# Encoder layer on one core: when two tiles of x and the small tables are loaded, against the modulation's weights and w_in

## The chip, the cores and the metric

One core of one Trainium2 chip. The metric is the device time of one execution in microseconds (us), the median of three runs for the kernel before. The core has TensorE (PE; PEld is its weight load), VectorE (DVE), ScalarE (ACT), GpSimd (POOL) and SyncE (SP), and 16 DMA engines that carry what SP, ACT and POOL issue.

## The reference

One encoder layer over two sequences, 256 prompt tokens and 1024 sample tokens, of width 1024, all in float32. What matters here is its beginning:

```python
mod = jax.nn.silu(c) @ w_ada + b_ada
sh1, sc1, g1, sh2, sc2, g2 = split(mod, 6)
u = _layer_norm(x) * (1 + sc1) + sh1
h = u @ w_in
```

`c` is one conditioning vector per sequence. From `h` come the queries, keys, values and latents of two attention groups (grouped-query attention with rotary positions, and multi-head latent attention), then follow the output projection, a layer norm, a SwiGLU feed-forward part and a last layer norm.

## The kernel before

The 1280 tokens are 10 tiles of 128 rows (tiles 0 and 1 are the prompt). To keep float32 accuracy, each operand of the large products is split into a high and a low part, and three matmuls (lines 239 to 241) make one product. The stages follow one another: `modulation`, `projections`, `attention`, `output`, `gate_up`, `down`. The first two share the first 60 us, and only they are touched.

`modulation` (L245) needs the first 2048 columns of `w_ada`, 8 MB, in eight chunks of 1024 KB, one for each eighth of the sum (`load_w_ada`, L274). `multiply` (L278) makes the product: for each chunk j it waits for that chunk and does four matmuls of 512 columns into four strips of one bank (eight MATMUL rows in the trace, as each is done in two passes), and counts `mod_done`. `add_bias` (L292, VectorE), four transposes (L289) and `columns` (L939, VectorE) make the two factors per column that scale and shift x. The buffer of `w_ada` is then used again: POOL loads `w_in` into it in eight pieces of 592 KB (then `w_uq` and `w_ukv`), the first of them when `mod_done` is 6 (`AHEAD`, L324), never more than four under way (L326). ScalarE splits each piece into its high part (`split_hi`, L298, which counts `hi_done`), VectorE makes the low part (`split_lo`, L303, `lo_done`).

`projections` (L343) runs tile by tile in `TURNS`. For a tile t: SP loads x into `xt[:, t % 2]` (`load_x`, which waits until `x_hat` of tile t - 2 has been made); VectorE takes its moments (`moments`, L930, which waits for the load), ScalarE the root (`root_x`, L673), VectorE makes `x_hat` (L949); TensorE transposes it (L565, called at L629); ScalarE scales and shifts it to `u_t` (L772) and rounds it to `u_hi` (L785); VectorE makes `u_lo` (L1052); TensorE multiplies with `w_in` (`h_first`, L578, for tile 0, piece by piece as `lo_done` rises; `h_bank`, L568, for the others); ScalarE copies h out (L684). The norms, rotary positions and latents of a tile follow in the next turns; they need the tables (`rope`, `inv_n`, four gains), for which VectorE waits at L1045, in turn 2.

Each engine works through its own list in order. Those that matter for the change:

- SP (L479): before this list, two short loads of `c` (L315). Then x tiles 0 and 1, the eight chunks of `w_ada`, six loads of tables, `load_x(2)`, and in the turns `load_x(n + 3)` and the stores.
- VectorE (L916): `moments(0)`, `moments(1)` (L936, L937), then `x_hat(0)`, `x_hat(1)`, `add_bias`, `columns`, `split_lo` of piece 0, and in turn 0 `u_lo` of tile 0, `split_lo` of pieces 1 to 7, `moments(2)`; in turn 1 `u_lo` of tile 1, `x_hat(2)`, the last three `split_lo`, `moments(3)`.
- ScalarE (L666): `root_x(0)`, `root_x(1)`, `split_hi` of piece 0 (L759), then, when the columns are there (L764), `u_t` and `u_hi` of tile 0, `split_hi` of pieces 1 to 7, `u_t` and `u_hi` of tile 1, `root_x(2)`, the copies of h.
- TensorE (L623): the transposes of tile 0 (which wait for its `x_hat`, L627), then `multiply` (L631), the transposes of tile 1, `h_first`.
- POOL (L317): three short fills, the identity's load, and then the pieces as told above.

```python
        moments(0)                     # VectorE, L936
        moments(1)
...
        x_hat(0)                       # VectorE, L1032
        x_hat(1)
        k.add_bias(dve)
...
                pe.wait_ge(xhat_ready, n + 1)     # TensorE, L627
                for g in range(2):
                    transposes(n, g, ...)
            if n == 0:
                k.multiply(pe)
```

Of the kernel before, what the change touches and what calls it, by code (L numbers as in the profile page):

```python
# [29 lines left out]
KT = D // P  # L30
# [24 lines left out]
def rows(ap, n=P):  # L55

    return ap.rearrange("(t p) m -> p t m", p=n)
# [118 lines left out]
def load_first_head(k, eng):  # L176

    (q_hi, q_lo), (k_hi, k_lo) = k.qa_t, k.ka_t
    (qa, qb), (ka, kb) = k.qs, k.ks
    head = lambda x: x[0:DA, 0:EARLY_TILES * P]  # L180
    cols = slice(0, EARLY_TILES * P)
    approx = [(qa[0][0:DA, cols], head(q_hi)), (qa[0][DA:P, cols], head(q_lo)), (ka[0][0:DA, cols], head(k_hi)), (ka[0][DA:P, cols], head(k_hi))]
    exact = [(qb[0][0:DA, cols], head(q_hi)), (kb[0][0:DA, cols], head(k_lo))]
    for jobs, done in ((approx, k.first_in[0]), (exact, k.first_in[1])):
        for dst, src in jobs:
            eng.dma_start(dst.bitcast(F32), src).then_inc(done, 16)


def copy_first_head(k, eng, t, q_hi, q_lo, k_hi, k_lo):

    (qa, qb), (ka, kb) = k.qs, k.ks
    cols = slice(t * P, (t + 1) * P)
    head = lambda x: x[0:DA, 0, :]
    approx = [(qa[0][0:DA, cols], head(q_hi)), (qa[0][DA:P, cols], head(q_lo)), (ka[0][0:DA, cols], head(k_hi)), (ka[0][DA:P, cols], head(k_hi))]
    exact = [(qb[0][0:DA, cols], head(q_hi)), (kb[0][0:DA, cols], head(k_lo))]
    for jobs, done in ((approx, k.first_in[0]), (exact, k.first_in[1])):
        for dst, src in jobs:
            eng.dma_start(dst.bitcast(F32), src.bitcast(F32)).then_inc(done, 16)


def load_second_head(k, eng):

    (q_hi, q_lo), (qa, qb) = k.qa_t, k.qs
    head = lambda x: x[DA:2 * DA, :]
    for dst, src in [(qa[1][0:DA, :], head(q_hi)), (qa[1][DA:P, :], head(q_lo)), (qb[1][0:DA, :], head(q_hi))]:
        eng.dma_start(dst.bitcast(F32), src).then_inc(k.second_in, 16)
# [23 lines left out]
def xrow(k, t):  # L230

    if t < NTP:
        return k.i["x_prompt"][0, t * P:(t + 1) * P, :]
    return k.i["x_sample"][0, (t - NTP) * P:(t - NTP + 1) * P, :]
# [10 lines left out]
def modulation(k, stage, block):  # L245
# [15 lines left out]
    hi_done, lo_done = k.sem("w_hi_done"), k.sem("w_lo_done")  # L261


    pieces = [(rows(k.i["w_in"][0])[:, j, :], wa[:, j, 0:W_IN], k.win[0][:, j, :], k.win[1][:, j, :]) for j in range(KT)]
# [2 lines left out]
    raw_in = [k.kept_sem(f"raw_in{m}") for m in range(4)]  # L267
    AHEAD = KT - 2

    k.lo_done, k.pieces = lo_done, len(pieces)  # L270
    k.ident_in, k.eps_ready = ident_in, k.sem("eps_ready")
    k.wada = k.i["w_ada"][0].rearrange("(p j) n -> p j n", j=KT)

# [69 lines left out]
def projections(k, stage, block):  # L343
# [11 lines left out]
    xt = early("x_tile", [P, 2, D])  # L355
# [36 lines left out]
    def mla_tr(t):  # L392

        if t < NT - 2:
            return qm_tr[:, :, :], qm_trh[:, :, :], kn_tr[:, :, :], kn_trh[:, :, :]
        if t == NT - 2:
            return (u_raw[0:DM, 1, :, :], u_raw[0:DM, 3, :, :].bitcast(F32R),
                    xh[:, 1, 512:].rearrange("p (h c) -> p h c", h=4), u_raw[:, 2, 4:8, :].bitcast(F32R))
        return (xt[0:DM, 0, :].rearrange("p (h c) -> p h c", h=HM), xt[0:DM, 1, :].rearrange("p (h c) -> p h c", h=HM).bitcast(F32R),
                xh[:, 0, 0:512].rearrange("p (h c) -> p h c", h=4), xh[:, 0, 512:].rearrange("p (h c) -> p h c", h=4).bitcast(F32R))  # L400

    def gqa_tr(t):

        if t < NT - 2:
            return q_tr[:, :, :], q_trh[:, :, :], k_tr[:, :, :], k_trh[:, :, :]
        if t == NT - 2:
            return u_raw[:, 0, 0:4, :], u_raw[:, 0, 4:8, :].bitcast(F32R), u_raw[:, 2, 0:2, :], u_raw[:, 2, 2:4, :].bitcast(F32R)
        return (uf[:, 0:4, :], uf[:, 4:8, :].bitcast(F32R),
                xh[:, 1, 0:256].rearrange("p (b c) -> p b c", b=2), xh[:, 1, 256:512].rearrange("p (b c) -> p b c", b=2).bitcast(F32R))

    x_in = [k.sem(f"pj_x_in{s}") for s in range(2)]
    tabs_in, modp = k.sem("tabs_in"), k.sem("mod_plus_one")
    var_ready, std_ready, xhat_ready = k.sem("pj_var"), k.sem("pj_std"), k.sem("pj_xhat")
# [14 lines left out]
    def tcols(t):  # L428
        return slice(t * P, (t + 1) * P)
# [24 lines left out]
    def grouped_stored(eng):  # L454

        eng.wait_ge(out_q, 32 * (NT - 1))
        eng.wait_ge(out_k, 64 * (NT - 1))
        eng.wait_ge(k.last_out, 16 * 6)
        eng.wait_ge(k.first_in[0], 192)
        eng.wait_ge(k.first_in[1], 96)  # L460
# [11 lines left out]
    def grouped(t):  # L472

        q, qh, kt, kh = gqa_tr(t)
        jobs = [(rows(d)[:, :, tcols(t)], x) for d, x in zip(k.qa_t, (qh.bitcast(F32), q))]
        jobs += [(d[:, tcols(t)], x) for d, x in zip(k.ka_t, (kh[:, 0, :].bitcast(F32), kt[:, 0, :]))]
        return jobs + [(d[:, tcols(t)], x) for d, x in zip(k.kr_t, (kh[0:ROPE, 1, :].bitcast(F32), kt[0:ROPE, 1, :]))]

    @block.sync  # L479
    def _(sp):  # L480
        for t in range(2):
            sp.dma_start(xt[:, t, :], xrow(k, t)).then_inc(x_in[t], 16)
        k.load_w_ada(sp)
        sp.dma_start(tab[:, :, :], rows(k.i["rope"])).then_inc(tabs_in, 16)
        sp.dma_start(inv_n[:, :], k.i["inv_n"].partition_broadcast(P)).then_inc(tabs_in, 16)
        for m, g in enumerate(("gqa_q_norm", "gqa_k_norm")):
            sp.dma_start(gain_qk[:, m, :], k.i[g][0, :].partition_broadcast(P)).then_inc(tabs_in, 16)
        sp.dma_start(gain_lat[:, 0:RQ], k.i["mla_q_norm"][0, :].partition_broadcast(P)).then_inc(tabs_in, 16)
        sp.dma_start(gain_lat[:, RQ:], k.i["mla_kv_norm"][0, :].partition_broadcast(P)).then_inc(tabs_in, 16)

        def load_x(t):
            sp.wait_ge(xhat_ready, t - 1)
            sp.dma_start(xt[:, t % 2, :], xrow(k, t)).then_inc(x_in[t % 2], 16)

        load_x(2)
        def store(dst, src, done):

            for d, x in zip(dst, src):
                sp.dma_start(d, x).then_inc(done, 16)

        def store_va(t):
            sp.wait_ge(va_lo, t + 1)
            store([d[tcols(t), :] for d in k.va], [x[:, :].bitcast(F32) for x in va_s], out_v)

        def store_grouped(t):
            jobs = grouped(t)
            sp.wait_ge(q_lo, t + 1)
            store([d for d, _ in jobs[0:2]], [x for _, x in jobs[0:2]], out_q)
            sp.wait_ge(k_lo, t + 1)
            store([d for d, _ in jobs[2:]], [x for _, x in jobs[2:]], out_k)  # L510

        def store_mla(t):
            q, qh, kn, knh = mla_tr(t)
            sp.wait_ge(qm_lo, t + 1 if t < A else t)
            store([rows(d, DM)[:, :, tcols(t)] for d in k.qm_t], [qh.bitcast(F32), q], out_qm)
            sp.wait_ge(kn_lo, t + 1 if t < A else t)
            store([rows(d)[:, :, tcols(t)] for d in k.kn_t], [knh.bitcast(F32), kn], out_kn)

        def store_vm(t):
            sp.wait_ge(vm_lo, t + 1)  # L520
            store([d[tcols(t), :] for d in k.vm], [x[:, :].bitcast(F32) for x in vm_s], out_vm)

        def copy_tile(t):
            sp.wait_ge(q_lo, t + 1)
            sp.wait_ge(k_lo, t + 1)
            q, qh, kt, kh = gqa_tr(t)
            copy_first_head(k, sp, t, qh, q, kh, kt)

        for n in TURNS:
            if n + 3 < NT:  # L530
                load_x(n + 3)
            if n >= 4:
                store_grouped(n - 4)
            if n >= 5:
                store_mla(n - 5)
            if n >= 2:
                store_va(n - 2)
            if n >= 4:
                store_vm(n - 4)
        store_grouped(A - 1)  # L540
        sp.wait_ge(h_ready, len(BANKS_H) * NT)
        sp.wait_ge(out_q, 32 * EARLY_TILES)
        sp.wait_ge(out_k, 64 * EARLY_TILES)
        load_first_head(k, sp)
        store_vm(A - 1)
        store_mla(A - 2)
        copy_tile(A)
        copy_tile(B)
        store_grouped(A)
        store_va(B)  # L550
        grouped_stored(sp)
        load_second_head(k, sp)
        store_vm(A)
        store_mla(A - 1)
        store_vm(B)
        store_mla(B)
# [2275 lines left out]
```

## Time and profile before

| | |
|---|---|
| median of 3 runs | 1714.36 us (1713.32 to 1715.95) |
| the profiled execution | 1711.78 us |
| its span, first to last instruction | 1710.0 us |
| TensorE (matmul) busy | 1614.0 us, 94% |
| VectorE busy | 1143.0 us, 67% |
| ScalarE busy | 860.8 us, 50% |
| GpSimd busy | 536.9 us, 31% |
| moved by DMA | 266.38 MB, mean 156 GB/s |

The profile is of one execution. Its times count from the start of the span. A row of an engine's order of work gives the start, the length, the engine, the line, the operation with what it writes and reads, how many instructions the row merges, and in brackets the engine's idle time ahead of it with what ended that. SPq rows are SP's issues of transfers; the transfer itself lands later. A group's "to landing" is the time from issue to the last byte. PEclk is TensorE's granted clock as a share of 2.4 GHz.

### The profile page before, as it was taken

Reading aid. Unit: us, or ns where it says so; the run is one execution under the profiler, and the core shown is the slowest. Engines: PE = TensorE matmul, PEld = TensorE weight load, DVE = VectorE, ACT = ScalarE, POOL = GpSimd, SP = SyncE. Lnnn points to the kernel's source line nnn. Section 1 sums busy time; section 2 is a strip of 40 time slices with the busy share of each in tenths; the row PEclk is TensorE's granted clock in tenths of the full one; section 3 lists DMA queues with packets and bytes.
Section 4 is the critical chain, followed back from the end, with each engine's and each line's share of the span. In section 5 each row is a group of like instructions: output and inputs, shape, how many; then the busy total and the mean of one; then the engine's idle time right before and its main releaser. Section 6 shows DMA issues by size and latency. Waiting matters only on the chain.

```text
span 1710.0 us, 24149 instructions
## 1 busy us (share of the span) xinstructions
PE 1614.0 (94%) x8925; PEld 1380.4 (81%) x8925; DVE 1143.0 (67%) x1549; ACT 860.8 (50%) x1473; POOL 536.9 (31%) x541
## 2 busy tenths in 40 slices
PE   4999967999999999999978999999999999999998
PEld 2999964666667777777768999999999998888886
DVE  3899986868867878657775554555455446554698
ACT  3566555757766767766654333333333334544330
POOL 1233345100221211001243564655565554031000
PEclk8999988999999999999989999999999999999999
DMA  9244468646553543153353534543454347855752
GB/s 363 88 120 138 125 183 237 179 129 178 149 116 104 137 109 94 55 177 138 124 169 126 160 117 133 160 138 116 141 160 141 118 151 282 313 170 179 232 193 93
DMA packets 175910, 266.38 MB, mean 156 GB/s; under 512 B 20760, under 2 KB 118552, under 8 KB 172208
## 3 DMA queue, kind: packets, MB, share of 16 engines
q1 hardware_dynamic: 150812, 171.00, 31.3%
q0 software_dynamic: 20016, 75.71, 15.4%
q10 hardware_dynamic: 4964, 18.11, 3.4%
q8 instruction: 72, 1.18, 0.3%
q14 instruction: 46, 0.38, 0.1%
HBM read 177.42 MB, written 86.87 MB: 155 GB/s over the span
## 4 chain that ended last, share of the span: by engine, by line
PE 73%; DVE 14%; ACT 5%; DMA 3%; issue 3%; SPq 1%; POOL 1%; ACTq 0%; DVEq 0%; POOLq 0%
PE pair L239 20%; PE pair L241 19%; PE pair L240 19%; PE pair L1397 4%; PE pair L1342 2%; PE pair L1343 2%; PE pair L1344 2%; DVE max_col L1537 2%; PE pair L1339 1%; PE pair L1340 1%; DMA w_ada_first<-in_w_ada 1%; DVE qk L1000 1%; DVE latents L992 1%; ACT p_f L1473 1%; PE pair L1424 1%
## 5 line engine op out<-in xcount | busy, mean ns | idle before, releaser
L239 PE MATMUL pair<-x_s_hi,gate_up_hi 128*128 128x384 f32 (+1 forms) x704 | 218.2, 310 | 5.2 <-issue 5.2
L241 PE MATMUL pair<-x_s_hi,gate_up_lo 128*128 128x384 f32 (+1 forms) x704 | 218.1, 310 | 0.0
L240 PE MATMUL pair<-x_s_lo,gate_up_hi 128*128 128x384 f32 (+1 forms) x704 | 218.0, 310 | 0.0
L1473 ACT ACTIVATE p_f<-pair 128x1024 f32<-128x1024 f32 (+1 forms) x144 | 140.8, 978 | 132.3 <-PE pair L1344 61.4
L1529 DVE TENSOR_TENSOR p_lo<-p_f,p_hi 128x1024 fp32r<-128x1024 f32 (+1 forms) x144 | 167.2, 1162 | 42.5 <-ACT p_hi L1477 42.0
L1537 DVE TENSOR_REDUCE max_col<-pair 128x1 f32<-128x1024 f32 x128 | 155.6, 1220 | 42.5 <-PE pair L1397 42.4
L2071 DVE TENSOR_TENSOR gate_up_lo<-gate_up_raw,gate_up_hi 128x512 fp32r<-128x512 f32 x86 | 98.5, 1147 | 84.9 <-ACT gate_up_hi L2063 84.7
L239 PE MATMUL pair<-down_hi,hidden_hi 128*128 128x512 f32 x385 | 150.1, 390 | 2.0 <-DVE hidden_a L2411 1.4
L240 PE MATMUL pair<-down_lo,hidden_hi 128*128 128x512 f32 x385 | 149.8, 389 | 0.0
L241 PE MATMUL pair<-down_hi,hidden_lo 128*128 128x512 f32 x385 | 149.8, 389 | 0.0
L1477 ACT ACTIVATE p_hi<-p_f 128x1024 fp32r<-128x1024 f32 (+1 forms) x144 | 145.8, 1013 | 4.6
L239 PEld LDWEIGHTS pair<-x_s_hi,gate_up_hi 128*128 128x128 f32 x704 | 134.0, 190 | 5.8 <-issue 5.8
L240 PEld LDWEIGHTS pair<-x_s_lo,gate_up_hi 128*128 128x128 f32 x704 | 134.2, 191 | 0.0
L241 PEld LDWEIGHTS pair<-x_s_hi,gate_up_lo 128*128 128x128 f32 x704 | 134.1, 190 | 0.0
L239 PE MATMUL pair<-x_even_hi,gate_up_hi 128*128 128x384 f32 (+1 forms) x352 | 110.1, 313 | 8.5 <-POOL gate_up_lo L2071 8.5
L239 PE MATMUL pair<-p_hi,v_hi 128*65 128x512 f32 (+1 forms) x288 | 111.7, 388 | 2.1 <-DVE p_lo L1529 1.3
L241 PE MATMUL pair<-x_even_hi,gate_up_lo 128*128 128x384 f32 (+1 forms) x352 | 110.0, 313 | 0.0
L240 PE MATMUL pair<-x_even_lo,gate_up_hi 128*128 128x384 f32 (+1 forms) x352 | 109.9, 312 | 0.0
L240 PE MATMUL pair<-p_lo,v_hi 128*65 128x512 f32 (+1 forms) x288 | 109.7, 381 | 0.0
L241 PE MATMUL pair<-p_hi,v_lo 128*65 128x512 f32 (+1 forms) x288 | 109.7, 381 | 0.0
L2536 DVE TENSOR_TENSOR hidden_lo<-hidden_f,hidden_hi 128x640 fp32r<-128x640 f32 x77 | 68.7, 892 | 54.7 <-ACT down_hi L2531 54.3
L1397 PE MATMUL pair<-k_a,q_a 128*128 128x512 f32 (+3 forms) x288 | 93.0, 406 | 9.1 <-DVE max_col L1537 7.7
(331 smaller groups left out, 4087.3 us busy)
## 6 DMA issues: line engine op xcount, KB each, us to landing
w_ada_late<-in_w_ada ACTq DMA_DIRECT2D x16, 1024.0 KB, 5.3
hidden_f<-hidden_sums_rows SPq DMA_DIRECT2D x44, 320.0 KB, 3.1
hidden_rows<-hidden_a SPq DMA_DIRECT2D x39, 320.0 KB, 2.4
gate_up_raw<-in_w_gate SPq DMA_DIRECT2D x44, 256.0 KB, 3.7
gate_up_raw<-in_w_up SPq DMA_DIRECT2D x44, 256.0 KB, 4.2
down_blocks<-in_w_down SPq DMA_DIRECT2D x44, 256.0 KB, 4.4
down_sums_rows<-down_blocks POOLq DMA_DIRECT2D x22, 512.0 KB, 3.9
down_f<-down_sums_rows SPq DMA_DIRECT2D x44, 256.0 KB, 3.5
```

What stands on the lines that cost most here:

```text
L239: pe.matmul(out, a[0], b[0], start=start, stop=False, skip_group_check=onto)
L240: pe.matmul(out, a[0], b[1], start=False, stop=False, skip_group_check=onto)
L241: return pe.matmul(out, a[1], b[0], start=False, stop=stop, skip_group_check=onto)
L1342: pe.matmul(dst, ks[0][n][0:DM + 1, kk], qs[0][s][0:DM + 1, q], start=True, stop=False)
L1343: pe.matmul(dst, ks[1][n][0:DM, kk], qs[0][s][0:DM, q], start=False, stop=False)
L1397: mm = pe.matmul(dst, qs[0][s][0:w, q], ks[0][n][0:w, key], start=True, stop=True)
L1473: act.activation(pf[:, c % PS, 0:w], src, ACT.Exp, scale=scale).then_inc(e_done, 1)
L1477: act.activation(ph[0][:, c % PS, 0:w], pf[:, c % PS, 0:w], ACT.Copy).then_inc(p_hi, 1)
L1529: dve.tensor_tensor(ph[1][:, c % PS, 0:w], pf[:, c % PS, 0:w], ph[0][:, c % PS, 0:w], ALU.subtract).then_inc(p_lo, 1)
L1537: dve.reduce_max(mcol[:, NTP + i:NTP + i + 1], a_pair(m)[:, :, :].rearrange("p a b -> p (a b)"), AX.X).then_inc(a_free, 1)
L2071: eng.tensor_tensor(w_op[p][1][:, :, :], source[p], w_op[p][0][:, :, :], ALU.subtract).then_inc(k.w_lo, 1)
L2536: dve.tensor_tensor(k.h_op[m][1][:, :], k.h_raw[m][:, :], k.h_op[m][0][:, :], ALU.subtract)
```

## The change

Tile 1 of x is issued behind the eight chunks of `w_ada` instead of ahead of them. Tile 2 of x is issued next, ahead of the tables instead of behind them, after a new wait until ScalarE has split six pieces of `w_in` (`hi_done` at least 6); the wait for `x_hat` of tile 0 is the one that `load_x(2)` had. The six loads of tables come behind tile 2. Nothing else is changed; `hi_done` is only made known to the second function.

```diff
-    k.lo_done, k.pieces = lo_done, len(pieces)
+    k.hi_done, k.lo_done, k.pieces = hi_done, lo_done, len(pieces)
...
     @block.sync
     def _(sp):
-        for t in range(2):
-            sp.dma_start(xt[:, t, :], xrow(k, t)).then_inc(x_in[t], 16)
+        sp.dma_start(xt[:, 0, :], xrow(k, 0)).then_inc(x_in[0], 16)
         k.load_w_ada(sp)
+        sp.dma_start(xt[:, 1, :], xrow(k, 1)).then_inc(x_in[1], 16)
+        sp.wait_ge(k.hi_done, KT - 2)
+        sp.wait_ge(xhat_ready, 1)
+        sp.dma_start(xt[:, 0, :], xrow(k, 2)).then_inc(x_in[0], 16)
         sp.dma_start(tab[:, :, :], rows(k.i["rope"])).then_inc(tabs_in, 16)
         sp.dma_start(inv_n[:, :], k.i["inv_n"].partition_broadcast(P)).then_inc(tabs_in, 16)
...
-        load_x(2)
```

## Rows read from the trace of the kernel before

**Rows 1.** Chain that ended last, in order of time, 0 to 60 us: start, length, what.

```profile
7.30 20.64 DMA w_ada_first<-in_w_ada
27.99 1.98 PE pair L284 x8
...
32.76 2.91 ACT u_t L772 x8
...
38.07 0.69 PE pair L239
...
52.95 0.52 ACT h L684
```

**Rows 2.** SP's issues in order of time, 0 to 130 us.

```profile
2.17 1.21 SPq L482 DMA_DIRECT2D x_tile<-in_x_prompt  x2
3.42 4.33 SPq L276 DMA_DIRECT2D w_ada_first<-in_w_ada  x8
7.79 0.44 SPq L484 DMA_DIRECT2D rope_tables<-in_rope  x1
...
26.25 34.30 SPq L493 DMA_DIRECT2D x_tile<-in_x_sample  x4
```

**Rows 3.** DMA issues, 0 to 60 us: count, KB each, median us from issue to landing.

```profile
w_ada_first<-in_w_in POOLq DMA_DIRECT2D x8, 592.0 KB, 8.5
...
w_ada_first<-in_w_ukv POOLq DMA_DIRECT2D x1, 512.0 KB, 4.1
rope_tables<-in_rope SPq DMA_DIRECT2D x1, 384.0 KB, 21.4
```

**Rows 4.** VectorE's work in order of time, 0 to 13.5 us.

```profile
6.74 1.42 DVE L933 BATCH_NORM_STATS2 x_stats<-x_tile 128x6 f32<-128x512 f32 x2 [6.74 <-DMA x_tile<-in_x_prompt]
...
8.32 1.37 DVE L933 BATCH_NORM_STATS2 x_stats<-x_tile 128x6 f32<-128x512 f32 x2
...
10.30 0.81 DVE L957 TENSOR_SCALAR x_hat<-x_tile,x_mean_var,x_std 128x1024 f32<-128x1024 f32 x1
```

**Rows 5.** TensorE's matmuls in order of time, 11 to 31 us.

```profile
11.26 1.94 PE L565 MATMUL pair<-ident,x_hat 128*128 128x128 f32 x8 [11.26 <-DVE x_hat L957]
13.13 3.45 PE L284 MATMUL pair<-w_ada_first,silu_c 128*32 128x512 f32 x24
...
22.89 1.06 PE L284 MATMUL pair<-w_ada_first,silu_c 128*32 128x512 f32 x8 [1.44 <-DMA w_ada_first<-in_w_ada]
25.38 1.94 PE L284 MATMUL pair<-w_ada_first,silu_c 128*32 128x512 f32 x8 [1.43 <-DMA w_ada_first<-in_w_ada]
27.99 1.93 PE L284 MATMUL pair<-w_ada_first,silu_c 128*32 128x512 f32 x8 [0.68 <-DMA w_ada_first<-in_w_ada]
```

**Rows 6.** Groups by line, TensorE: the second part of the modulation, during attention.

```profile
L1424 PE MATMUL pair<-w_ada_late,silu_c 128*32 128x512 f32 x128 | 14.1, 594 | 1.2 <-DVE max_col L1537 1.2
```

**Rows 7.** Stretches: length, busy time of PE, PEld, DVE, ACT, POOL, PEclk, DMA share, GB/s.

```profile
24.80:38.00 13.20, 7.18 (x28) 2.54 (x28) 3.87 (x8) 6.40 (x12) 3.48 (x8) 0.50 1.05 378
38.00:41.80 3.80, 3.73 (x11) 3.69 (x12) 3.80 (x4) 3.29 (x4) 0.79 (x2) 0.50 1.04 409
...
365.60:372.90 7.30, 7.21 (x65) 2.18 (x66) 0.10 (x2) 0.88 (x2) 0.00 (x0) 1.00 0.01 2
```

**Rows 8.** POOL's work in order of time, 24 to 62 us.

```profile
24.30 2.12 POOL L329 DMA_DIRECT2D w_ada_first<-in_w_in  x4 [22.09 <-PE pair L284]
```

**Rows 9.** ScalarE's work in order of time, 28 to 62 us.

```profile
30.93 1.19 ACT L301 ACTIVATE w_in_hi<-w_ada_first 128x1184 fp32r<-128x1184 f32 x1 [20.68 <-DMA w_ada_first<-in_w_in]
...
36.66 4.51 ACT L301 ACTIVATE w_in_hi<-w_ada_first 128x1184 fp32r<-128x1184 f32 x4
```

**Rows 10.** VectorE's work in order of time, 28 to 62 us.

```profile
37.93 6.59 DVE L306 TENSOR_TENSOR w_in_lo<-w_ada_first,w_in_hi 128x1184 fp32r<-128x1184 f32 x5
...
48.88 1.42 DVE L933 BATCH_NORM_STATS2 x_stats<-x_tile 128x6 f32<-128x512 f32 x2
```

**Rows 11.** DMA issues, 40 to 60 us: a tile alone on the transfers.

```profile
x_tile<-in_x_sample SPq DMA_DIRECT2D x1, 512.0 KB, 3.3
```

## The prediction

> **What bounds the kernel now.** The views were read in this order: the chain of waits, SP's queue in order of time, the DMA issues with their landings, then each engine's own order of work in the first 60 us. The chain of the opening [rows 1] runs through the last chunk of `w_ada` (20.64 us from its issue at 7.30 to its landing), the product with it (27.99), the modulation's columns, the first tile's `u_t` on ScalarE (32.76), its split, and then through TensorE alone, from 38.07 to 52.95, in `h_first`. So whatever moves the end of the modulation's product moves everything behind it. SP issues the two prompt tiles at 2.17, the eight chunks of `w_ada` from 3.42 and the rope table at 7.79 [rows 2]. The rope table, 384 KB, needs 21.4 us to land [rows 3]: 7.79 + 21.4 = 29.2, behind the last chunk of `w_ada`, which landed at 27.94. SP's transfers are served in the order of issue.
>
> VectorE's order decides the rest [rows 4]: moments of tile 0 at 6.74, moments of tile 1 at 8.32, and only then `x_hat` of tile 0 at 10.30. In the code `moments(1)` (L937) stands ahead of `x_hat(0)` (L1032), so tile 0's `x_hat` needs tile 1's load. TensorE transposes that `x_hat` at 11.26 and starts the modulation's product at 13.13 [rows 5], because in its order the transposes (L629) stand ahead of `multiply` (L631). Before, all this lay under the 20 us of waiting for `w_ada`, and the product kept pace with the chunks: the last group of eight matmuls started as its chunk landed.
>
> **Part 1: tile 1 is issued behind `w_ada`.** The queue up to and with tile 1 carries the same bytes as before (two tiles, eight chunks), in another order. It is drained when the last chunk was drained before, so tile 1 lands at about 27.9 instead of 8.3. VectorE waits for it. From the start of tile 1's moments to the first transpose it was 11.26 - 8.32 = 2.9, a little of it a wait for ScalarE's root, which now is long done. First transpose: 27.9 + 2.8 = 30.7. The product starts 13.13 - 11.26 = 1.87 later, at 32.6, with all of `w_ada` present.
>
> The eight chunks land 1.3 us earlier (half of 27.99 - 25.38, since 512 KB less is ahead of them). This gains nothing now: the product is no longer waiting for them.
>
> **Part 2: the product in one piece.** The same 64 matmuls with their operands present exist later in the kernel: 128 of them take 14.1 us [rows 6], so 64 take 7.1 and a group of eight 0.88. The granted clock was 1.00 there [rows 7], the higher of the two levels (2.4 GHz). At the lower one (0.50, 1.2 GHz) a group alone took 1.94 (25.38) against 1.06 (22.89) [rows 5, 7]. The windows view prints 1.00 for the opening, but the three groups from 13.13 took 3.45 us, where three at the high level would take 3 x 0.88 = 2.6 and three at the low level 5.3: TensorE began low and rose on the way, about 3.3 us after its first work. In `h_first` it was low from 38.07 to 41.8 [rows 7], 3.8 us. I take 3.3 to 3.8 us low from 30.7 on; 1.9 of that lie in the transposes (which were low before as well), the other 1.4 to 1.9 cost half of themselves, 0.8. End of the product: 32.6 + 7.1 + 0.8 = 40.5, against 29.97 before. If the clock never rises it is 32.6 + 14.2 = 46.8; that is the upper bound.
>
> **Part 3: POOL's queue of `w_in`.** POOL issues the first piece of `w_in` when six groups of the product are done (L324). That was at 24.30 [rows 8]; it becomes 40.5 - 2 x 0.88 + 0.35 = 39.1 (0.35 is what POOL took after the sixth group's end, 22.89 + 1.06 = 23.95). The transfers stand idle from 27.9 to then. ScalarE has `split_hi(0)` in its order ahead of `u_t` (L759), so the first piece's landing can hold the chain. Before it took 24.30 to 30.93 [rows 8, 9], 6.6 us, behind `w_ada`'s remainder and the tables. Now the queue is empty; the nearest row is `w_ukv`, 512 KB from POOL in 4.1 us [rows 3], at the end of a queue run dry. With 80 KB more, 4.3: landed at 43.4, split (1.19) by 44.6. The columns are ready 32.76 - 29.97 = 2.8 after the product, at 43.3, so the piece is the later one, by 1.3. `u_t` starts at 44.6 instead of 32.76: **+11.8 us**. Bounds: if the piece comes in time, 43.3, or 42.7 with the four bias transposes at the high clock, +10; if it takes 6.6 again, +14.1; with the product low throughout (sixth group at 43.2, columns at 49.6), +16.8.
>
> By the Trainium skill, page "DMA: Bandwidth & Descriptors", section "Anatomy of one DMA — SWDGE (gpsimd) path", a transfer from this queue costs about 2.0 us plus its bytes at 436 GB/s; that would be 2.0 + 1.4 = 3.4 us for the piece, and +10.9 in the sum (an estimate by that page). For `w_ukv` it gives 3.2, where the trace has 4.1.
>
> **Part 4: behind `u_t`.** From `u_t` to `h_first` and through it nothing gets longer. `h_first` starts at 38.07 + 11.8 = 49.9 and is TensorE's own work if the pieces hold out: they land 1.5 us apart (592 of 1024 KB at 2.6 us), the eighth at about 53.7; ScalarE splits pieces 1 to 4 in 4.51 us [rows 9], 1.13 each, so the seventh by 36.66 + 11.8 + 7.9 = 56.4; VectorE needs 6.59 / 5 = 1.32 each from 37.93 + 11.8 on [rows 10], so it is through by 59.0, and TensorE wants the last piece one eighth of `h_first` ahead of its end at 64.8, near 63. The clock at its start I take as before (low, then up): TensorE has almost no work between 41 and 49.9, as it had little before 38. If it is high throughout, that saves half of 3.8, 1.9; if it stays low as much longer, it costs as much.
>
> **Part 5: the new wait and what is queued behind it.** SP now waits for six splits on ScalarE before tile 2, the six table transfers, and tile 3 on. The sixth ends at 36.66 + 11.8 + 5 x 1.13 = 54.1. Tile 2 was issued at 26.25 [rows 2] and was there long before VectorE wanted it at 48.88 [rows 10]; that moment becomes 60.7, or 59.0 as VectorE is less held up by late pieces (both leave what follows no later than in the sum). A tile alone took 3.3 us [rows 11]: landed at 57.4, in time. With 8.5 us, what `w_in` took in a full queue [rows 3], it is 62.6, 2 us late. The tables follow at 0.44 us an issue [rows 2], done by 57.5, and are first wanted behind the copies of h at 52.95 + 11.8 = 64.8. The second new wait, for `x_hat` 1, stood there before and is met soon after the first transpose. Cost taken: 0; bound 2. A small gain is possible as `x_hat` of tile 2 may come earlier; before, it was only just late, and the chain went through ScalarE's copy of h, so I count 0.
>
> **Sum.** +11.8 us, all on the chain; the projections behind are one chain through VectorE and TensorE with every load tied to their progress, so nothing catches up. The profiled execution took 1711.78 (span 1710.0), 2.6 less than the median 1714.36. 1711.78 + 11.8 = 1723.6 for such an execution, 1714.36 + 11.8 = 1726.2 for the median.
>
> **Rivals.** *Not slower:* tile 1 lands early, beside `w_ada` rather than behind it. Then the product still keeps pace with chunks that come 1.3 us sooner: 1713.1, which is within what a measurement of this kernel can tell from no change (0.2%, 3.4 us). It decides if tile 1 lands by about 17: the chain from there, 4.7 to the product and 7.9 for it, then ends at 29.97. For it: nothing but that 16 engines serve one queue. Against it: the rope table's landing [rows 3]. The Trainium skill, same page, section "Queues, rings and completion order", says that completion is not first-in, first-out per issuing engine; no run here shows a tile overtaking eight chunks. Chance 0.04. *The clock stays low:* 1714.36 + 16.8 = 1731.2; against it the rise within 4 us at 13 and at 38. Chance 0.05. *The new wait bites:* tile 2 in 8.5 us, 1728.2; against it the empty queue. Chance 0.06. That the change does not do what it says is excluded by its lines.
>
> **Numbers.** Forecast (+10 to +14): 0.85. The range takes the earliest `u_t` (+10) with `h_first` all high (-1.9), 1722.5, less 1.0 for the spread of the runs shown (1713.32 to 1715.95), up to the low clock, 1731. Only the first rival gives "same" or "faster": faster 0.01, same 0.03, slower 0.96.
>
> **What would show it.** VectorE's second pair of moments near 28 instead of 8.3, waiting for `x_tile`; the first transpose near 31; the product one block of about 8 us; POOL's first `w_in` issue near 39; an idle stretch of the transfers from 28 to 39; `h_first` from about 50. Wrong it is if the second moments start before 17.

## The result and the profile after

The changed kernel took 1725.26 us (median of six runs, 1723.41 to 1727.37) against 1713.84 for the kernel before (six runs): a ratio of 1.0068, 95% interval 1.0055 to 1.0081, or +11.4 us between the medians (+11.7 by the ratio). Forecast were +11.8 (1726.2, range 1721.5 to 1731.0) and "slower". The profiled execution's span went from 1710.0 to 1722.3 us.

The time is lost ahead of 50 us. The chain of waits of the changed kernel, in order of time (start, length, what), against [rows 1]:

```profile
7.17 21.03 DMA x_tile<-in_x_prompt
28.21 0.70 DVE x_stats L935
...
29.95 0.83 DVE x_hat L959
30.92 1.94 PE pair L567 x8
32.86 5.99 PE pair L284 x48
...
39.15 4.00 DMA w_ada_first<-in_w_in
...
44.27 2.90 ACT u_t L774 x8
...
49.55 0.69 PE pair L239
```

The last chunk of `w_ada` has left the chain; in its place stands tile 1 of x, issued at 7.17 and landed 21 us later. Behind it come tile 1's moments, tile 0's `x_hat`, the transposes, the product, and then the first piece of `w_in`, which was not on the chain before.

VectorE and TensorE in order of time, against [rows 4, 5]:

```profile
7.05 1.42 DVE L935 BATCH_NORM_STATS2 x_stats<-x_tile 128x6 f32<-128x512 f32 x2 [7.05 <-DMA x_tile<-in_x_prompt]
...
28.21 1.42 DVE L935 BATCH_NORM_STATS2 x_stats<-x_tile 128x6 f32<-128x512 f32 x2 [19.50 <-DMA x_tile<-in_x_prompt]
...
29.95 0.81 DVE L959 TENSOR_SCALAR x_hat<-x_tile,x_mean_var,x_std 128x1024 f32<-128x1024 f32 x1
...
40.66 0.69 DVE L296 TENSOR_TENSOR mod_chunk<-pair,b_ada_rows 128x512 f32<-128x512 f32 x1 [8.97 <-PE pair L284]
```

```profile
30.92 1.94 PE L567 MATMUL pair<-ident,x_hat 128*128 128x128 f32 x8 [30.92 <-DVE x_hat L959]
32.79 7.72 PE L284 MATMUL pair<-w_ada_first,silu_c 128*32 128x512 f32 x64
```

VectorE sits idle for 19.50 us, nearly all of it with tile 0 ready to be normalised, and the product is one block of 7.72 us instead of eight groups that follow the chunks. POOL's and ScalarE's rows, against [rows 8, 9], and SP's, against [rows 2]:

```profile
39.15 2.12 POOL L329 DMA_DIRECT2D w_ada_first<-in_w_in  x4 [36.94 <-PE pair L284]
```

```profile
43.17 1.19 ACT L301 ACTIVATE w_in_hi<-w_ada_first 128x1184 fp32r<-128x1184 f32 x1 [12.96 <-DMA w_ada_first<-in_w_in]
44.27 2.89 ACT L774 ACTIVATE u_t<-pair,mod_in_t 128x128 f32<-128x128 f32 x8
```

```profile
53.67 0.33 SPq L486 DMA_DIRECT2D x_tile<-in_x_sample  x1
54.05 0.44 SPq L487 DMA_DIRECT2D rope_tables<-in_rope  x1
```

Stretches of the changed kernel, columns as in [rows 7]:

```profile
30.00:39.00 9.00, 8.08 (x60) 3.29 (x64) 1.66 (x3) 0.21 (x1) 0.00 (x0) 1.00 0.00 0
39.00:44.20 5.20, 2.17 (x20) 0.66 (x12) 1.36 (x5) 1.03 (x1) 2.62 (x5) 1.00 0.71 260
44.40:49.50 5.10, 2.20 (x8) 1.43 (x8) 2.61 (x3) 5.07 (x11) 1.59 (x3) 0.50 1.00 398
49.60:54.60 5.00, 5.00 (x16) 4.95 (x16) 5.00 (x4) 5.00 (x5) 1.62 (x3) 0.50 0.98 367
54.60:65.00 10.40, 10.40 (x60) 10.32 (x60) 7.59 (x10) 6.46 (x14) 0.00 (x0) 1.00 0.73 245
```

From 30 to 39 us no transfer moves at all (DMA share 0.00, 0 GB/s). `h_first` begins at 49.55 at the lower clock, as it did at 38, and stays there until 54.6.

### The profile page after: what moved, and what is told of

The parts are those of the page before. It is cut to its first block, busy times and chain, and to the rows that moved or that the text cites. A ratio compares the mean times of both kernels' runs of the same rounds, so it can differ in the third digit from the quotient of the medians.

```text
span 1722.3 us, 24150 instructions
## 1 busy us (share of the span) xinstructions
PE 1612.9 (94%) x8925; PEld 1383.6 (80%) x8925; DVE 1142.9 (66%) x1549; ACT 860.5 (50%) x1473; POOL 537.7 (31%) x541
## 4 chain that ended last, share of the span: by engine, by line
PE 74%; DVE 13%; ACT 5%; issue 3%; DMA 3%; SPq 1%; POOL 1%; ACTq 0%; DVEq 0%; POOLq 0%
PE pair L239 20%; PE pair L241 20%; PE pair L240 20%; PE pair L1399 3%; PE pair L1345 2%; PE pair L1344 2%; PE pair L1346 2%; DVE max_col L1539 2%; PE pair L1341 1%; PE pair L1342 1%; DMA x_tile<-in_x_prompt 1%; ACT p_f L1475 1%; DVE latents L994 1%; DVE qk L1002 1%; PE pair L1426 1%
```

## The experiments

All ran on one chip. Ratios are against the kernel before as measured beside each group of runs (median 1714.51 us for tile1_ahead, tile1_alone, xhat_first and tile1_behind_six, 1713.53 for the others); a gain or loss in us behind a ratio is that ratio's share of the kernel before. The kernels were profiled in one execution each.

**Tile 1 ahead again, the rest of the change kept (tile1_ahead).**

```diff
         sp.dma_start(xt[:, 0, :], xrow(k, 0)).then_inc(x_in[0], 16)
+        sp.dma_start(xt[:, 1, :], xrow(k, 1)).then_inc(x_in[1], 16)
         k.load_w_ada(sp)
-        sp.dma_start(xt[:, 1, :], xrow(k, 1)).then_inc(x_in[1], 16)
```

> The changed kernel with tile 1 of x issued ahead of w_ada again; tile 2 and the tables stay behind the new wait. Theory (all of the cost is tile 1's moments standing ahead of tile 0's x_hat on VectorE): the cost is gone, 1713.8 us, within 1.5 of the kernel before; moments of tile 1 near 8.3 us, the product's first matmul near 13, u_t near 32.8. Rival (the wait for six splits and what is queued behind it costs): it stays 2 us or more above the kernel before, with VectorE waiting for tile 2 or for the tables.

Measured: 1713.58 us, ratio 0.9994 (0.9985 to 1.0003). The cost is gone. VectorE did wait 0.76 us for tile 2, but with no effect: the row comes at 47.95 where the kernel before had it at 48.88 [rows 10].

```profile
47.95 1.42 DVE L935 BATCH_NORM_STATS2 x_stats<-x_tile 128x6 f32<-128x512 f32 x2 [0.76 <-DMA x_tile<-in_x_sample]
```

So the new wait and the later tables together cost nothing that can be measured, and gain nothing either.

**Only tile 1 moved, in the kernel before (tile1_alone).**

```diff
-        for t in range(2):
-            sp.dma_start(xt[:, t, :], xrow(k, t)).then_inc(x_in[t], 16)
+        sp.dma_start(xt[:, 0, :], xrow(k, 0)).then_inc(x_in[0], 16)
         k.load_w_ada(sp)
+        sp.dma_start(xt[:, 1, :], xrow(k, 1)).then_inc(x_in[1], 16)
```

> The kernel before with only tile 1 moved behind w_ada; tables and tile 2 are issued as before. Theory: the whole cost, +11.4 us on the kernel before (1725.3, within 1.5), the product one block from about 32.8 to 40.5 us. Rival (part of the cost is the new wait): clearly less than +11.4, under +9.

Measured: 1726.49 us, ratio 1.0072 (1.006 to 1.0085), +12.3. The whole cost, within the interval. Together the two runs put it on tile 1 alone. The product took longer in this profile than in the changed kernel's, at the same 64 matmuls with all operands present:

```profile
32.63 9.01 PE L284 MATMUL pair<-w_ada_first,silu_c 128*32 128x512 f32 x64
```

**The changed kernel's loads, with tile 0's `x_hat` ahead of tile 1's moments (xhat_first).**

```diff
         moments(0)
-        moments(1)
...
         x_hat(0)
+        moments(1)
         x_hat(1)
```

> The changed kernel with the same order of loads, but on VectorE x_hat of tile 0 stands ahead of the moments of tile 1. Theory: TensorE's first transpose is back near 11 us, the product keeps pace with the chunks (last group near 26.7 us), and what is left is that the bias addition now stands behind tile 1's moments and x_hat (27.9 to 31.0 us, against 30.06 before): +0.9 us on the kernel before, 1714.7, within 1.5. Rival (the order of the loads itself, or the idle stretch of the transfers, costs): +5 us or more.

Measured: 1715.12 us, ratio 1.0004 (0.9995 to 1.0013). One line moved on VectorE takes the cost away, with the loads as late as in the changed kernel and tile 1 landing at the same time (28.23). So it was not the late load by itself that cost, but what stood behind it in VectorE's list. The trace is as expected: the first transpose is back at 11.52, the last group of the product starts at 26.97, and the bias addition comes at 31.19, behind tile 1. The 0.9 us expected for that are not separated from none.

```profile
11.52 1.94 PE L567 MATMUL pair<-ident,x_hat 128*128 128x128 f32 x8 [11.52 <-DVE x_hat L958]
...
26.97 1.06 PE L284 MATMUL pair<-w_ada_first,silu_c 128*32 128x512 f32 x8 [0.95 <-DMA w_ada_first<-in_w_ada]
...
28.23 1.42 DVE L935 BATCH_NORM_STATS2 x_stats<-x_tile 128x6 f32<-128x512 f32 x2 [16.86 <-DMA x_tile<-in_x_prompt]
...
31.19 0.68 DVE L296 TENSOR_TENSOR mod_chunk<-pair,b_ada_rows 128x512 f32<-128x512 f32 x1
...
31.93 1.12 PE L289 MATMUL pair<-ident,mod_chunk 128*128 128x128 f32 x4 [3.89 <-DVE mod_chunk L296]
```

**Tile 1 behind six chunks (tile1_behind_six), and behind three (tile1_behind_three).** The edit to the changed kernel, in effect, with 6 or 3 for n (the load of tile 1 behind the eight chunks is taken out):

```diff
         for j in range(KT):
+            if j == n:
+                sp.dma_start(xt[:, 1, :], xrow(k, 1)).then_inc(x_in[1], 16)
             sp.dma_start(wa[:, j, :], k.wada[:, j, 0:WIDE]).then_inc(wa_in[j], 16)
```

> The changed kernel with tile 1 issued behind six chunks of w_ada instead of eight. Theory: tile 1 lands two chunks (5.0 us) earlier, near 23.2 us, the product starts near 27.8 and ends near 35.5 with all chunks there: 5.0 us less than the changed kernel, 1720.2, within 1.5. Rival (not the landing of tile 1 but where the chunks of w_ada lie): as the changed kernel, 1725, or as the kernel before, 1713.8.

Measured: 1721.66 us, ratio 1.0038 (1.0025 to 1.005), +6.5. Tile 1's moments began at 22.96, the product at 27.53, and `u_t` at 39.44, 4.8 us ahead of the changed kernel's.

```profile
22.96 1.42 DVE L937 BATCH_NORM_STATS2 x_stats<-x_tile 128x6 f32<-128x512 f32 x2 [14.55 <-DMA x_tile<-in_x_prompt]
...
27.53 7.97 PE L286 MATMUL pair<-w_ada_first,silu_c 128*32 128x512 f32 x64
...
39.44 2.88 ACT L776 ACTIVATE u_t<-pair,mod_in_t 128x128 f32<-128x128 f32 x8
```

> The changed kernel with tile 1 issued behind three chunks of w_ada. Theory (a threshold: tile 1 costs nothing as long as the product can catch up with the chunks): it lands near 15.7 us, the product starts near 20.3 with four chunks there and has caught up by the last one; the bias addition is near 30 us as before: 1713.8 us, within 1.5 of the kernel before. Rival (the cost grows in proportion to the chunks ahead of tile 1): three eighths of 11.4, +4.3 us, 1718.

Measured: 1713.14 us, ratio 0.9998 (0.9989 to 1.0006). Moments at 15.38, and the product had caught up by the last chunk:

```profile
19.95 6.77 PE L286 MATMUL pair<-w_ada_first,silu_c 128*32 128x512 f32 x56
27.86 1.06 PE L286 MATMUL pair<-w_ada_first,silu_c 128*32 128x512 f32 x8 [1.14 <-DMA w_ada_first<-in_w_ada]
```

The cost is not in proportion to the number of chunks ahead of tile 1. Tile 1 landing at 15.4 costs nothing that can be measured, at 23.0 it costs 6.5, at 28.2 11.7 (by the ratios): between the last two, about a microsecond for each one of lateness. Carried back at that slope, the cost begins at about 16.5; that is an estimate, as no run lies between 15.4 and 23.0, and it fits the 17 of the first rival.

**The pieces of `w_in` let go earlier (pieces_early).** The changed kernel with

```diff
-    AHEAD = KT - 2
+    AHEAD = 1
```

> The changed kernel with POOL's first pieces of w_in let go as soon as the product has done with their chunk, not after six groups. Theory (the first piece's landing holds u_t by 1.4 us): the first piece is there by 39, u_t starts when the columns are there, at 42.9 instead of 44.27 us, 1.4 us less than the changed kernel: 1723.9 us. Rival (the columns or the clock set u_t, not the piece): u_t at 44.3 and 1725.3 us.

Measured: 1722.52 us, ratio 1.0054 (1.0042 to 1.0066), against 1.0068 (1.0055 to 1.0081) for the changed kernel. The intervals overlap, so the time alone doesn't settle it; the trace of one execution shows the step:

```profile
38.52 1.19 ACT L301 ACTIVATE w_in_hi<-w_ada_first 128x1184 fp32r<-128x1184 f32 x1 [8.78 <-DMA w_ada_first<-in_w_in]
43.91 2.90 ACT L774 ACTIVATE u_t<-pair,mod_in_t 128x128 f32<-128x128 f32 x8 [4.20 <-DVE mod_in_t L948]
```

```profile
32.31 9.21 PE L284 MATMUL pair<-w_ada_first,silu_c 128*32 128x512 f32 x64
...
41.66 0.69 DVE L296 TENSOR_TENSOR mod_chunk<-pair,b_ada_rows 128x512 f32<-128x512 f32 x1 [10.45 <-PE pair L284]
```

ScalarE has the piece split long before and waits for the columns. From the bias addition to `u_t` it is 43.91 - 41.66 = 2.25 us here and 44.27 - 40.66 = 3.61 in the changed kernel: the piece held `u_t` by 1.36, as forecast. `u_t` itself did not come at 42.9, since the product took 9.21 us in this execution instead of 7.72; so `h_first` began only 0.3 us earlier (49.21 against 49.55).

**A better order for the same loads (bias_first).** The changed kernel with the bias addition ahead of tile 1 on VectorE, and the first piece's split ahead of tile 1's root on ScalarE:

```diff
-        moments(1)
...
         x_hat(0)
-        x_hat(1)
         k.add_bias(dve)
+        moments(1)
         columns()
+        x_hat(1)
...
         root_x(0)
+        k.split_hi(act, 0)
         root_x(1)
-        k.split_hi(act, 0)
```

> The changed kernel's order of loads, with VectorE's order x_hat 0, bias addition, moments of tile 1, columns, x_hat 1, and on ScalarE the split of the first piece ahead of tile 1's root. Theory: w_ada's last chunk lands 1.1 us earlier than before (26.97, as it did with x_hat first), the bias addition starts near 28.2, u_t near 31.6 instead of 32.76: 1.2 us less than the kernel before, 1713.0, within 1.5. Rival (the waits left on tile 1 and on tile 2 eat the gain): 1 us or more above the kernel before.

Measured: 1711.98 us, ratio 0.9991 (0.9982 to 1.0). The interval just reaches no change; the trace has the gain where it was expected (`u_t` at 31.72 instead of 32.76 [rows 1]).

```profile
31.72 2.90 ACT L774 ACTIVATE u_t<-pair,mod_in_t 128x128 f32<-128x128 f32 x8 [0.34 <-DVE mod_in_t L947]
```

The span of that execution (1711.6) shows no gain on the kernel before (1710.0); its `h_first` ran at the lower clock for 5.7 us instead of 3.8, as the stretches below show.

**The same with matmuls nobody reads (bias_first_filled).**

```diff
+        def fill(pe, times):
+            for _ in range(2 * times):
+                pe.matmul(bank(k, 6)[:, 0:256], k.ident[:, :], k.silu_c[:, :, :].rearrange("p j c -> p (j c)"), start=True, stop=True)
...
             mm.then_inc(mod_done, 1)
+            if 3 <= j < KT - 1:
+                k.fill(pe, 1)
...
+            if n == 1:
+                fill(pe, 2)
             if n < NT:
                 pe.wait_ge(xhat_ready, n + 1)
...
+            if a == 0:
+                fill(pe, 1)
             if 0 <= a < NT:
                 pe.wait_ge(u_ready, a + 1)
```

> As bias_first, with matmuls whose result nobody reads (the identity with the conditioning vector, into a free bank) between the last chunks, behind the bias transposes and ahead of h_first, to keep TensorE at work. Theory (h_first starts at the lower clock only because TensorE had little to do ahead of it): the granted clock stays 1.00 through h_first, which takes some 13.0 us instead of 14.9, and the bias transposes and the product's last groups are at the higher level: 2 to 3 us less than bias_first, near 1710.5. Rival (h_first is bound by its pieces, or the clock is not held): as bias_first, within 1.

Measured: 1710.08 us, ratio 0.9982 (0.9972 to 0.9993): faster than both kernels, by 3.1 us on the kernel before. Against bias_first the intervals overlap. Stretches of the two, bias_first ahead, then the filled one:

```profile
29.50:37.00 7.50, 3.32 (x12) 2.15 (x12) 5.46 (x12) 6.73 (x13) 2.65 (x5) 0.50 1.02 404
37.00:42.70 5.70, 5.69 (x17) 5.62 (x18) 5.70 (x5) 5.70 (x6) 1.08 (x2) 0.50 1.01 380
```

```profile
16.00:28.50 12.50, 9.79 (x60) 3.50 (x56) 0.73 (x2) 0.00 (x0) 2.12 (x4) 1.00 1.01 417
28.50:34.40 5.90, 3.74 (x22) 2.95 (x23) 4.29 (x10) 5.03 (x11) 1.39 (x3) 1.00 1.02 402
34.50:37.90 3.40, 3.17 (x10) 2.36 (x9) 3.16 (x3) 3.40 (x5) 1.18 (x3) 0.50 1.00 389
```

Between the chunks the clock stayed at 1.00 from 16 us on, and the four bias transposes ran at it (0.66 us, against 1.11 in bias_first). In `h_first` the expectation missed: the clock still fell, at 34.5, just ahead of its start at 36.02, and rose again at 37.9. But it was low there for 1.9 us, where bias_first was low for 5.7. In these two executions the spans are 1711.6 and 1707.7; by the medians the fill is worth 1.9, which the intervals don't separate from none. What the matmuls nobody reads are worth by themselves is therefore not shown.

## Why the prediction was right

It was right in the way and in the size. Each step stands in the trace, some with sizes that were off:

- **Order of the queue (part 1).** Tile 1 was to land at 27.9; VectorE began its moments at 28.21. First transpose 30.92 (forecast 30.7), product 32.79 (32.6). That VectorE's list makes tile 0 wait for tile 1 was the argument the whole forecast hung on; the run with `x_hat` first shows it, and the run with tile 1 alone shows that nothing else is needed.
- **The product in one piece (part 2).** End at 32.79 + 7.72 = 40.5, as forecast. That was partly luck: the time that TensorE stays at the lower clock, taken as 3.3 to 3.8 us, was a term with a wider spread. The same 64 matmuls took 7.72, 9.01 and 9.21 us in three kernels in which TensorE has the same work up to there.
- **POOL's pieces (part 3).** First issue 39.15 (39.1); landed by 43.17, 4.0 us after it (forecast 4.3, from `w_ukv`'s row). `u_t` at 44.27 (44.6), so +11.5 (+11.8). The estimate after the Trainium skill's page "DMA: Bandwidth & Descriptors", section "Anatomy of one DMA — SWDGE (gpsimd) path", was 3.4 us for the piece; the measured 4.0 lies between that and the 4.3, and decides. The experiment with earlier pieces measured the hold of the piece over the columns as 1.36 (forecast 1.3).
- **Behind `u_t` (part 4).** `h_first` at 49.55 (49.9). It was low for 5.1 us rather than the 3.8 taken from before, which costs (5.1 - 3.8) / 2 = 0.6: `h_first` ends 12.1 us later than before, and the span is 12.3 longer. The pieces held out, though with less room than worked out: ScalarE waited for the eighth, which came at 55.9 and not at 53.7, and TensorE went on without a gap.

```profile
55.92 1.20 ACT L301 ACTIVATE w_in_hi<-w_ada_first 128x1184 fp32r<-128x1184 f32 x1 [1.19 <-DMA w_ada_first<-in_w_in]
```

- **The new wait (part 5).** Here a size was off: tile 2 was taken to land 3.3 us after its issue, in time; it took 60.30 - 53.67 = 6.6 us, and VectorE waited for it:

```profile
60.30 1.42 DVE L935 BATCH_NORM_STATS2 x_stats<-x_tile 128x6 f32<-128x512 f32 x2 [1.68 <-DMA x_tile<-in_x_sample]
```

The row of a tile alone [rows 11] was the wrong one to take: this tile shared the transfers with the last pieces of the weights (DMA share 0.98 from 49.6 to 54.6). It cost nothing all the same, since 60.30 is ahead of the 60.7 up to which the working had room. TensorE came to the transposes of tile 2 without a gap behind `h_first`, where before it had waited 0.74 us for that tile's `x_hat`; the changed kernel's chain first, then TensorE's row before:

```profile
64.80 0.19 PE pair L241
64.99 0.87 PE pair L567 x8
```

```profile
53.65 1.09 PE L565 MATMUL pair<-ident,x_hat 128*128 128x128 f32 x8 [0.74 <-DVE x_hat L957]
```

The run tile1_ahead had a shorter wait of this kind (0.76 us), also without a cost.

The rivals are out. Tile 1 did not land early, beside the chunks, but at 28.21; the point of decision that this rival gave, 17 us, fits the two runs with tile 1 in between, which lie at 15.4 and 23.0. The clock did not stay low: the product took 7.72 us, not 14.2. The new wait made VectorE wait, but not the chain.

## What to carry to other kernels

Before a load is moved back, look in the list of the engine that waits for it for what stands behind that wait, and follow it to the engines that need it: here one tile's statistics stood ahead of another tile's normalisation, and TensorE's product waited for it, at a cost of 11 us. In this kernel the transfer could be late at no cost as long as the work behind it could still catch up, and beyond that cost about its full lateness; such a point can be worked out from the trace, and tested by putting the load at two or three places. Reordering the waiting engine's list can take such a cost away as well as reordering the loads: `x_hat` first came to 1.0004 of the kernel before, tile 1 ahead to 0.9994.

## What was not expected of the hardware

How long TensorE stays at the lower level after it begins to work varied more than two rows of one trace had suggested: `h_first` was low for 3.8 us in the kernel before [rows 7], 5.1 in the changed one, 5.7 in bias_first, and 5.8 in tile1_ahead (38.1 to 43.9, granted clock 0.51), whose `h_first` starts at 38.13 as the kernel before's does at 38.07. These are single executions of different kernels, so how much is the execution and how much the kernel stays open. With half of the low time lost each time, the opening differs by up to a microsecond for it. The stretches view prints 1.00 for the time ahead of the clock's first record (the changed kernel's transposes at 30.92 lie in it), although eight of them took 1.94 us there, as they did before [rows 5]. And the clock fell once more in the filled kernel, although TensorE was busy for 3.74 of the 5.9 us ahead of it; why just then stays open.
